# Token halves across layer boundaries: the units on both sides of three boundaries, and the last unit, run over 256 tokens at a time

**Trace summary.** How to read it: one execution, slowest core, us unless ns; L and a number is a source line. 1 busy time by engine, 2 the same in 40 slices (tenths; PEclk the granted TensorE clock), 3 DMA queues, 4 the chain that set the end, 5 groups by cost and what they waited for, 6 DMA issues and landing times.

```text
span 1961.7 us, 24115 instructions
## 1 busy us (share of the span) xinstructions
PE 1890.3 (96%) x9162; PEld 1533.1 (78%) x9162; DVE 987.4 (50%) x1369; ACT 728.8 (37%) x1212; POOL 212.7 (11%) x214
## 2 busy tenths in 40 slices
PE   8999999999999999999999999998999999999996
PEld 6785577887888888867888788887788868888885
DVE  5957946543644343566633366333564263344344
ACT  4126855434423132441124411244453353223232
POOL 0410021000330000003310033101200000000000
PEclk9999999999999999999999999999999999999998
DMA  4320024312233332323332033311341223332321
GB/s 159 88 95 12 1 91 144 120 33 86 76 97 97 96 96 86 98 75 86 97 96 76 26 94 97 99 52 59 113 154 62 64 66 97 97 96 87 98 95 53
DMA packets 85656, 167.34 MB, mean 85 GB/s; under 512 B 5568, under 2 KB 5696, under 8 KB 85312
## 3 DMA queue, kind: packets, MB, share of 16 engines
q1 hardware_dynamic: 85568, 166.15, 27.5%
HBM read 164.03 MB, written 2.10 MB: 85 GB/s over the span
## 4 chain that ended last, share of the span: by engine, by line
PE 87%; DVE 6%; ACT 4%; issue 2%; POOL 1%; DMA 0%; SPq 0%; ACTq 0%; POOLq 0%; DVEq 0%
PE ps L1420 76%; PE ps L1444 2%; DVE half L970 1%; PE ps L1479 1%; PE ps L1654 1%; DVE w_lo L926 1%; PE ps L1523 1%; DVE small L1126 1%; PE ps L1646 1%; PE ps L1517 1%; ACT w_hi L575 1%; PE ps L1404 1%; PE ps L1599 1%; PE ps L1584 1%; PE ps L1593 1%
## 5 line engine op out<-in xcount | busy, mean ns | idle before, releaser
L926 DVE TENSOR_TENSOR w_lo<-raw,w_hi 128x1024 fp32r<-128x1024 f32 x304 | 377.2, 1241 | 739.5 <-ACT w_hi L575 737.8
L575 ACT ACTIVATE w_hi<-raw 128x1024 fp32r<-128x1024 f32 x304 | 321.6, 1058 | 907.2 <-PE ps L1420 901.5
L1420 PE MATMUL ps<-act_hi,w_lo 128*128 128x512 f32 x1392 | 547.5, 393 | 5.5 <-DVE w_lo L926 4.0
L1420 PE MATMUL ps<-act_lo,w_hi 128*128 128x512 f32 x1408 | 548.9, 391 | 0.0
L1420 PE MATMUL ps<-act_hi,w_hi 128*128 128x512 f32 x1392 | 542.0, 389 | 0.0
L1420 PEld LDWEIGHTS ps<-act_hi,w_lo 128*128 128x128 f32 x1392 | 261.7, 188 | 63.7 <-DVE w_lo L926 5.7
L1420 PEld LDWEIGHTS ps<-act_lo,w_hi 128*128 128x128 f32 x1408 | 266.6, 189 | 57.2 <-issue 1.9
L1420 PEld LDWEIGHTS ps<-act_hi,w_hi 128*128 128x128 f32 x1392 | 261.6, 188 | 55.0
L1420 PE MATMUL ps<-ff_hi,w_lo 128*128 128x512 f32 x512 | 201.7, 394 | 0.0
L1420 PE MATMUL ps<-ff_lo,w_hi 128*128 128x512 f32 x512 | 201.7, 394 | 0.0
L1420 PE MATMUL ps<-ff_hi,w_hi 128*128 128x512 f32 x512 | 201.7, 394 | 0.0
(11 more groups left out here) (163 smaller groups left out, 2052.0 us busy)
## 6 DMA issues: line engine op xcount, KB each, us to landing
raw<-in_db_w_qkv SPq DMA_DIRECT2D x72, 512.0 KB, 3.7
raw<-in_w_up SPq DMA_DIRECT2D x64, 512.0 KB, 3.8
raw<-in_w_down SPq DMA_DIRECT2D x64, 512.0 KB, 3.7
raw<-in_xa_wkv SPq DMA_DIRECT2D x32, 512.0 KB, 3.8
raw<-in_da_w_qkv SPq DMA_DIRECT2D x24, 512.0 KB, 3.7
raw<-in_xa_wq SPq DMA_DIRECT2D x16, 512.0 KB, 4.5
raw<-in_xa_wo SPq DMA_DIRECT2D x16, 512.0 KB, 3.7
raw<-in_da_w_o SPq DMA_DIRECT2D x8, 512.0 KB, 3.7
```

What stands on the lines that cost most here:

```text
L575: nc.scalar.activation(w_hi[:, g % 2], raw[:, g % 4], ACT.Copy).then_inc(w_hi_ready, 1)
L926: nc.vector.tensor_tensor(w_lo[:, g % 2], raw[:, g % 4], w_hi[:, g % 2].bitcast(f32), ALU.subtract).then_inc(w_lo_ready, 1)
L1420: last = nc.tensor.matmul(ps[:, s + m, 0:width], left, right, start=(k == 0 and n == 0 and not early), stop=(k == KT - 1 and n == 2))
```

**Old kernel.**

| what | value |
|---|---|
| measured, median of 3 runs | 1963.16 us |
| the profiled execution's own time | 1963.4 us |
| its span, mean granted clock | 1961.7 us, 0.989 |
| TensorE busy | 1890.3 us (96%) |
| VectorE / ScalarE / GpSimd busy | 50% / 37% / 11% |
| L575 ScalarE `w_hi<-raw`, 304 times | 1058 ns each |
| L926 VectorE `w_lo<-raw,w_hi`, 304 times | 1241 ns each |
| all waits of TensorE before L1404 | 20.1 us, of which 11.4 in 3 (`act_hi`) |
| chain that ended last | PE 87%, DVE 6%, ACT 4% |

**Reference program.**

```python
def rms_norm(x, g):
    y = x * lax.rsqrt(jnp.mean(x * x, axis=-1, keepdims=True) + NORM_EPS)
    return y * g

def reference(...):
    for i in range(2):
        h = rms_norm(x, mix_pre_g[i])
        mix = diff_attention(h, ...) if i == 0 else dilated_attention(h, ...)
        x = x + rms_norm(mix, mix_post_g[i])
        h = rms_norm(x, xa_pre_g[i])
        x = x + rms_norm(memory_cross_attention(h, mem, ...), xa_post_g[i])     # ends in @ wo (1024 x 1024)
        h = rms_norm(x, ffn_pre_g[i])
        x = x + rms_norm(jnp.square(relu(h @ w_up[i])) @ w_down[i], ffn_post_g[i])   # 1024 -> 4096 -> 1024
    return x
```

**Change tried.** Seven units (the last and first units at `xa0`, `ff0`, `xa1`, and the last unit of all) run first over tokens 0 to 255 (front) with all four weight pairs, then over tokens 256 to 511 (back) with the same pairs, which stay in four buffers of `w_hi` and `w_lo`. Each half has its own half banks. The statistic is split too: the front one stands ahead of the second pair of the last unit's back half, the back one ahead of the second pair of the next unit's front half. The roots, the y and x tiles, `act_hi` and `act_lo` are made for the front first, then for the back. The front squares of the last four tiles come after the front half, the back squares and (in the feed-forward) the back shares behind the fifth front tile. The early start on k = 0 is dropped. The output is stored in front halves of two tiles and back halves of one (12 transfers for 8). The scratch space for dynamic transfers is set to 1024. Squares, Ln and Exp of each half are the same operations on 256 columns.

```diff
-BOUNDARY_TILES = (3, 5)
+BOUNDARIES = {"xa0": 0, "ff0": 1, "xa1": 2, "ff1": 3}
+HALVED = (0, 1, 2)
+HALVES = (slice(0, S // 2), slice(S // 2, S))
+FRONT, BACK = HALVES
+FRONT_PAIRS = {1: 1, 3: 2, 6: 3}
+LATE_TILES = range(KT // 2, KT)
...
+        def half_bank(u, m, n):
+            return ps[:, 4 * (u % 2) + 2 * n + m // 2, (m % 2) * (S // 2):(m % 2 + 1) * (S // 2)]
+        def both_halves(u, m):
+            return ps[:, 4 * (u % 2) + m // 2:4 * (u % 2) + 4:2, (m % 2) * (S // 2):(m % 2 + 1) * (S // 2)]
+        def half_stat(name, n):
+            return ps[:, stat_bank(name) - 1 + n, 0:S // 2]
...
-                if g >= 2:
-                    v, j = divmod(g - 2, 4)
+                if g >= 4:
+                    v, j = divmod(g - 4, 4)
                     if j < 3:
                         act.wait_ge(pair_used, ii * 6 + (3 * v + j + 1))
                     else:
                         act.wait_ge(bank_done, ii * 8 + 4 * (v + 1))
-                nc.scalar.activation(w_hi[:, g % 2], raw[:, g % 4], ACT.Copy).then_inc(w_hi_ready, 1)
+                nc.scalar.activation(w_hi[:, g % 4], raw[:, g % 4], ACT.Copy).then_inc(w_hi_ready, 1)
...
+            def boundary(name, post, layer, gains_name, v, square_front, square_back):
+                b = BOUNDARIES[name]
+                for k in LATE_TILES:
+                    square_front(k)
+                root_front(name)
+                if layer is not None:
+                    heads_of(4 * v + 4)
                 for k in range(KT):
-                    renew(layer, gains_name, k, post_norm(post))
-                    if k in BOUNDARY_TILES:
-                        heads_of(4 * u + 2 + BOUNDARY_TILES.index(k))
+                    if layer is not None:
+                        renew_front(b, layer, gains_name, k)
+                    if k == 5:
+                        for late in LATE_TILES:
+                            square_back(late)
+                    if layer is not None and k in FRONT_PAIRS:
+                        heads_of(4 * v + 4 + FRONT_PAIRS[k])
+                root_back(name)
+                if layer is not None:
+                    for k in range(KT):
+                        renew_back(post, layer, gains_name, k)
...
+            def post_normed_front(b, post, layer, gains_name, i):
+                in_banks = post % 3 == 1 and i >= 4
+                v = UNITS[f"xo{layer}"] + 1
+                nc.vector.scalar_tensor_tensor(
+                    y_sb[:, i, FRONT], half_bank(v, i - 4, 0) if in_banks else y_sb[:, i, FRONT],
+                    gcol(layer, gains_name, i), rstd[:, FRONT], ALU.mult, ALU.mult).then_inc(y_front, 1)
+                dve.wait_ge(y_front, KT * b + i + 1)
+                nc.vector.tensor_tensor(x_sb[:, i, FRONT], x_sb[:, i, FRONT], y_sb[:, i, FRONT],
+                                        ALU.add).then_inc(x_front, 1)
...
+            def normed_rest_front(b, layer, gains_name, k):
+                dve.wait_ge(hi_front, KT * HALVED.index(b) + k + 1)
+                nc.vector.scalar_tensor_tensor(act_lo[:, k, FRONT], x_sb[:, k, FRONT], gcol(layer, gains_name, k),
+                                               act_hi[:, k, FRONT].bitcast(f32), ALU.mult,
+                                               ALU.subtract).then_inc(lo_front, 1)
...
+            def boundary(stat, post, layer, gains_name, name, next_layer, next_gains, v, share_back=None):
+                b = BOUNDARIES[stat]
+                if name:
+                    rests_of(4 * v + 4)
+                dve.wait_ge(rstd_front, b + 1)
                 for i in range(2):
-                    post_normed(post, layer, gains_name, i)
+                    post_normed_front(b, post, layer, gains_name, i)
                 for k in range(KT):
-                    normed_rest(name, next_layer, next_gains, k, x_added(post))
+                    if name:
+                        dve.wait_ge(x_front, KT * b + k + 1)
+                        normed_rest_front(b, next_layer, next_gains, k)
                     if k + 2 < KT:
-                        post_normed(post, layer, gains_name, k + 2)
-                    square_sum(name, k - 1)
-                    if k in BOUNDARY_TILES:
-                        rests_of(4 * u + 2 + BOUNDARY_TILES.index(k))
+                        post_normed_front(b, post, layer, gains_name, k + 2)
+                    if k == 5 and share_back:
+                        for m in range(4):
+                            share_back(m)
+                    if name and k in FRONT_PAIRS:
+                        rests_of(4 * v + 4 + FRONT_PAIRS[k])
+                dve.wait_ge(rstd_ready, STATS[stat] + 1)
+                for i in range(2):
+                    post_normed_back(post, layer, gains_name, i)
+                for k in range(KT):
+                    if name:
+                        normed_rest_back(post, name, next_layer, next_gains, k)
+                    if k + 2 < KT:
+                        post_normed_back(post, layer, gains_name, k + 2)
+                    if name:
+                        square_sum(name, k - 1)
...
-                unit(u + 4 * c + 3, share_of(1, c), second=4)
-                dve.wait_ge(rstd_ready, STATS[f"ff{layer}"] + 1)
+                v = u + 4 * c + 3
+                for j in range(2, 4):
+                    rests_of(4 * v + j)
+                def last_share(m, n, out_sem):
+                    tile = y_sb[:, 4 + m, HALVES[n]]
+                    dve.wait_ge(bank_out[v % 2], banks_out(v - 2, m))
+                    nc.vector.tensor_tensor(tile, half_bank(v, m, n), tile, ALU.add).then_inc(out_sem, 1)
+                def share_back(m):
+                    dve.wait_ge(bank_done, 4 * v + (m | 1) + 1)
+                    last_share(m, 1, bank_out[v % 2])
+                for m in range(4):
+                    dve.wait_ge(front_done, 4 * BOUNDARIES[f"ff{layer}"] + (m | 1) + 1)
+                    last_share(m, 0, share_front)
                 if layer == 0:
-                    boundary(2, 0, "ffn_post_g", "pre1", 1, "mix_pre_g", UNITS["qkv1a"])
+                    boundary("ff0", 2, 0, "ffn_post_g", "pre1", 1, "mix_pre_g", v, share_back)
                 else:
-                    for i in range(KT):
-                        post_normed(5, 1, "ffn_post_g", i)
+                    boundary("ff1", 5, 1, "ffn_post_g", None, None, None, v, share_back)
...
+            def unit_in_halves(u, hi, lo, split, front=None, before_pair={}, last_bank=None, boundary=None):
+                pe.wait_ge(bank_out[u % 2], 4 * (u // 2))
+                for n, cols in enumerate(HALVES):
+                    for j in range(4):
+                        if (n, j) in before_pair:
+                            before_pair[n, j]()
+                        if n == 0:
+                            pe.wait_ge(w_lo_ready, 4 * u + j + 1)
+                        for a in range(2):
+                            k = 2 * j + a
+                            if n == 0 and front is not None:
+                                pe.wait_ge(lo_front, KT * front + k + 1)
+                            elif n == 0 or front is not None:
+                                pe.wait_ge(lo_ready, split + k + 1)
+                            wh, wl = w_hi[:, j, a], w_lo[:, j, a]
+                            for m in range(4):
+                                c = slice(m * P, (m + 1) * P)
+                                if last_bank and n == 1 and k == 0 and m % 2 == 0:
+                                    last_bank[m // 2]()
+                                passes = ((wl[:, c], hi[:, k, cols]), (wh[:, c], lo[:, k, cols]),
+                                          (wh[:, c], hi[:, k, cols]))
+                                for i, (left, right) in enumerate(passes):
+                                    last = nc.tensor.matmul(half_bank(u, m, n), left, right,
+                                                            start=(k == 0 and i == 0 and m % 2 == 0),
+                                                            stop=(k == KT - 1 and i == 2), skip_group_check=True)
+                                if k == KT - 1 and n == 0 and boundary:
+                                    last.then_inc(front_done, 1)
+                                if k == KT - 1 and n == 1:
+                                    last.then_inc(bank_done, 1)
+                        if n == 1 and j < 3:
+                            last.then_inc(pair_used, 1)
...
+            def statistic_front(name):
+                v, b = STAT_BEFORE[name], BOUNDARIES[name]
+                pe.wait_ge(bank_out[v % 2], 4 * (v // 2))
+                pe.wait_ge(sq_summed, summed(name))
+                nc.tensor.matmul(half_stat(name, 0), ones[:, :], sq[:, 0, FRONT], start=True, stop=False)
+                for k in LATE_TILES:
+                    pe.wait_ge(sq_front, 4 * b + k - 3)
+                    last = nc.tensor.matmul(half_stat(name, 0), ones[:, :], sq[:, k, FRONT],
```

(169 more changed lines are left out.)

5 lines of the change are left out of this document (2 added, 3 removed).

**Forecast.** TensorE was taken to bound the kernel at full clock, with losses at the boundaries. Boundaries 19, last units -1, new waits -6 and the end +7 summed to 19 us: 1963 to 1944 us, range 1938 to 1952.

**Effect.** The kernel needs nearly the same time, 0.4% less.

The changed kernel takes 1955.88 us (median of 7 runs, 1952.79 to 1958.12) beside 1963.16 us for the kernel before on the same chip (7 runs): ratio 0.996, 95% interval 0.9951 to 0.9969. That is 7.3 us faster where 19 were forecast. The profiled execution took 1953.03 us.

A forecast was written before the change was run, and what follows sets the result against it.

The forecast's parts named there:

- Three boundaries would save 19 us before costs: First units behind the boundaries: TensorE goes straight on; a halved one takes 22.1 us, saving 6.6; 19 for three.
- A 256-column matmul takes 0.115 us, so a halved unit costs 0.3 us: Halved units: 192 matmuls at 0.115 us; a last unit costs 22.1 instead of 21.8 us, 1 us for four.
- The back statistic of the feed-forward waits 1 to 2 us, behind five front tiles: After the feed-forward unit: the back statistic waits 1 to 2 us for back shares placed behind five front tiles.
- The cross-attention output units wait about 1.5 us each for weights: Two cross-attention output units: ScalarE's pairs sit behind copies and squares, VectorE follows; about 1.5 us each.
- The end gives 7 us: Kernel end, only back halves remain: 2.15 us less statistic, about 0.6 less root, 5.2 less tiles; 7 us kept.
- Nothing else changes: Stretches outside boundaries, halved units, weight waits and the end: the forecast sum gives them no term.
- The danger named: Seven halved units: weight loads hold 256-column matmuls to 0.14 us, 34 us more, ending near 1975 us; slower given 0.04.

The follow-up runs named there:

- the old pace outside the halved units: Changed kernel, but outside the seven halved units ScalarE again waits until the weight pair two back has been used: 1953.43 us, ratio 0.9949.

**Why the prediction was wrong in size.**

The change makes the kernel 7.3 us faster (ratio 0.996, 0.9951 to 0.9969), not 19. The direction was right: at the two boundaries behind the cross-attention (`xa0`, `xa1`) TensorE no longer waits 3.8 us nor restarts at half clock, and only half-width work is left behind the last product. **The main cause of the small gain is that the boundary behind the feed-forward of layer 0 (`ff0`), where some 4 us were counted, gave nothing. Its back statistic comes before its operands are ready, and TensorE stands still for 4.0 us and then runs at half clock.** With that statistic put two weight pairs later and nothing else changed, the kernel took 1950.6 us beside 1956.2. The next causes in size are that the halved matmuls over `act_hi` and `act_lo` take 0.120 us each, not 0.115, and that the end of the kernel gave 2 us less than forecast.

- *Three boundaries would save 19 us before costs.* From the first matmul behind the cross-attention to the statistic behind the next unit it was 71.3 and 71.2 us and is 67.8, which is 3.4 gained at each of the two, after all costs; the forecast's own terms leave about 4.8 (6.6 less 0.3 for the last unit and 1.5 for weights). The failed term here is the matmul interval: it adds 1.8 us in the two halved units. The statistic in two parts adds some tenths, and the wait for weights came out 1.1 us smaller.
- *A 256-column matmul takes 0.115 us, so a halved unit costs 0.3 us.* This was taken from the 87 matmuls that the profile counts in 10 us of the memory units. The count takes in those that only overlap the stretch; from one start to the next it is 0.118 us there. In the same way the 44 at full width, counted over `ff_hi` and `ff_lo`, gave 0.227 where these take 0.2333; that 0.227 is right over `act_hi` and `act_lo` (0.2266) is luck. Halved, it is 0.120 us over `act_hi` and `act_lo` and 0.1134 over `ff_hi` and `ff_lo`. So a halved unit over `act` takes 192 x 0.120 = 23.0 us beside 96 x 0.2266 = 21.8, 1.3 us more, and one over `ff` 0.6 us less. Five of the seven are of the first kind: 5 x 1.3 - 2 x 0.6 = 5 us in all, beside 7 x 0.3 = 2 us by the forecast's figures. With the weights moved by 21.6 KB, `ff` changed from 113 to 120 ns and from 233 to 227 ns with the same instructions, so the placement in SBUF has a part in the interval. The Trainium skill ("TensorE: Matmul & The Clock Gate", section "Wait — 56ns, not 53.3ns?") gives N ÷ 2.4 GHz plus about 2.5 ns between the starts of back-to-back matmuls at full clock. By that, as an estimate, 109 and 216 ns. The rows here lie 4 to 11 and 11 to 18 ns above it, and the measurement decides.
- *The back statistic of the feed-forward waits 1 to 2 us, behind five front tiles.* It waited 4.0. This is the step that failed most. The back shares stand in the loop's sixth turn, but VectorE's y and x tiles run two ahead of that loop. So VectorE came to them at 849.0, after all eight front tiles of y and x, six of `act_lo` and three weight rests of 1.22 us each, while TensorE had stood at the statistic since 845.9. Then the clock cost more: the remaining eight matmuls took 3.78 us at a granted 0.5 instead of 1.99, and the next ones began at half rate. The clock restart was charged to the old kernel, but not to a wait that the new one brings. The stretch came out 0.5 to 1.2 us longer than before instead of some 4 shorter; with the statistic two pairs later it was 3.5 us shorter. What follows the wait varies: half clock lasted 6.8 us in one trace and 3.4 in another of the same kernel, and with the weights moved a wait of 3.6 us left the clock full.
- *The cross-attention output units wait about 1.5 us each for weights.* They wait only about 0.4 us each, from one matmul's start to the next. The order was right: ScalarE's copies and squares, then the rest on VectorE, which took 2.01 us beside a GpSimd sum. The price was too high.
- *The end gives 7 us.* It gave 5.0. Two terms were mis-sized. The statistic saves nothing in sum, as the front half (2.17 us) is still TensorE's and now stands inside the last unit: from that unit's start to the statistic's end it is 26.8 us, and 22.4 + 4.3 before. And a half tile of y and x takes 0.86 us where 0.75 was taken (11.2 less 5.2 us for eight), as a half instruction costs over half of a whole one (0.42 us for 0.69). From the end of the statistic to the end of the span it went from 15.1 to 10.1 us.
- *Nothing else changes.* Where the change acts, the profiled run gained 3.4 + 3.4 - 1.2 + 5.0 = 10.6 us; the attention stretch of layer 1, which the change doesn't halve, gave back 2.2 us there, and 5.0 in a repeated run. TensorE ran at half clock for 10.2 and 17.0 us of that stretch, and for 3.4 before. If half of the additional time is lost (an estimate), that is 3.4 and 6.8 us and covers it. What brings these stretches is open. One candidate is that four weight buffers let two rests run back to back beside GpSimd's sums: two sums take 1.53 us instead of one, and TensorE waits 3.2 us for the memory squares, 1.8 before. With the old pace outside the halved units the wait is 1.9 us and the kernel takes 1953.4 us, with intervals that overlap, and still 10.2 us of that stretch are at half clock. With the four buffers alone, put into the kernel before, it took 1961.3 us beside 1962.6. The Trainium skill ("SBUF — State Buffer", section "SBUF: two separate sides") says that GpSimd and a VectorE instruction with two SBUF inputs share one pair of ports, which one of them holds for its whole instruction. The trace agrees: such a sum takes 0.74 us alone and 1.54 beside a rest.

The danger named was that 256-column matmuls would be held up by their weight loads, run at 0.14 us and cost 34 us. They ran at 0.113 to 0.120 us and cost 5 us beside full width. Whether weight loads have a part in that is not shown.

**What to carry to other kernels.**

When a unit is cut into halves so that a reduction hides under its second half, place each part of the reduction by when its last operand is ready on the slowest feeding engine, read from that engine's own program order: a statistic two pairs too early cost 4.0 to 4.7 us here, the wait and the half clock behind it. A reduction moved under other work of the same engine is still paid for on that engine; only the waits around it go. Read the interval of a narrower matmul from one start to the next, with the operands and the placement that it will have, since 6 ns in 1,000 matmuls is 6 us.

**What was not expected of the hardware.**

For matmuls at full clock the interval depends on where the operands lie in SBUF, by 6 to 7 ns: 227 or 233 ns at 512 columns and 113 or 120 ns at 256, and what is the faster pair at one width was the slower at the other (`act` 227 and 120, `ff` 233 and 113). Moving the weights by about 21.6 KB a partition turned `ff` to 227 and 120. That is one trace against six, and placement isn't all: the memory units took 118 ns in layer 0 and 113 in layer 1 of one run of the changed kernel.

The same kernel varied by 5 to 6 us from run to run (1952.8 to 1958.1). In the traces the stretch through layer 1 with the same instructions differs by up to 3 us (660.4 and 663.2), with 10.2 and 17.0 us of it at half clock. A term of 2 us can't be read from one pair of traces unless the half-clock time of both is counted too.
